# Sixteen units of the first projections as three products of fp32r parts, and one channel tile of the convolution summed on GpSimd

## What was changed

Four of the 20 units stay float32 products on the first input tiles, from weight tiles of their own (`EW`). The other sixteen are three products of parts: ScalarE writes the high part of the weights and of the input, GpSimd writes the low part of each weight tile (128x1024) and of each input tile (128x512), the latter work having been VectorE's during attention. For channel tile 0 of the convolution, ScalarE writes the 30 products of taps in pairs and GpSimd sums them with 14 additions of 128x1024; VectorE keeps 90 taps and adds GpSimd's two halves. The split of the convolution's output moves into the end of attention. The 12 later modulation sums of the opening move to `mix1`. The channel sum on TensorE comes one unit later. Below is the core of the diff.

```diff
+FIRST = 4
 RING = []
 for _name, _n in STREAM:
     if _name not in ("ada", "cakv"):
-        RING.append((_name, _n))
+        RING.append((_name, _n - FIRST if _name == "glu" else _n))
...
-        def dve_input_low(dve, i):
-
-            for k in range(2 * i, min(2 * i + 2, DT)):
-                nc.vector.tensor_tensor(h_lo[k], h_tiles[k], H1P[0][k], ALU.subtract).then_inc(s_hlow, 1)
+        def act_front_high(act, u):
+
+            slot = u % W_SLOTS
+            act.wait_ge(w_full[slot], 16 * (u // W_SLOTS + 1))
+            nc.scalar.activation(FHI[:, slot, :], W[:, slot, :], ACT.Copy).then_inc(f_whi, 1)
+
+        def pool_front_low(pool, u):
+
+            slot = u % W_SLOTS
+            pool.wait_ge(f_whi, u + 1)
+            nc.gpsimd.tensor_tensor(WR_LO[:, slot, :], W[:, slot, :], FHI[:, slot, :], ALU.subtract).then_inc(f_wlo, 1)
+
+        def pool_input_low(pool, k):
+
+            pool.wait_ge(f_used, k + 1 if k < DT - 1 else DT - 1 + FIRST)
+            pool.wait_ge(s_act, BASE["qkv"].act + k + 1)
+            nc.gpsimd.tensor_tensor(h_lo[k], h_tiles[k], H1P[0][k], ALU.subtract).then_inc(s_hlow, 1)
+
+        def act_tap_pair(act, n):
+
+            act.wait_ge(s_cv[0], 1 if n < 2 else max(2, n - 1))
+            for h in range(2):
+                t = 2 * n + h + 1
+                at = LEAD - CONV_K + t + 1
+                nc.scalar.activation(TPR[n % 2][:, h * S:(h + 1) * S], GLU[:, 0, at:at + S], ACT.Copy,
+                                     scale=prm("w_dw_conv", t)).then_inc(f_prod, 1)
+
+        def pool_tap_pair(pool, n):
+
+            pool.wait_ge(f_prod, 2 * n + 2)
+            if n > 1:
+                pool.wait_ge(s_cv[0], n)
+            nc.gpsimd.tensor_tensor(TACC, TPR[0] if n == 1 else TACC, TPR[n % 2], ALU.add).then_inc(s_cv[0], 1)
+
+        def pe_front_unit(pe, u, ev_wait):
+
+            slot = u % W_SLOTS
+            pe.wait_ge(f_wlo, u + 1)
+            pe.wait_ge(s_ev, ev_wait)
+            for k in range(DT):
+                if u == 0:
+                    pe.wait_ge(s_hlow, k + 1)
+                w_hi, w_lo = (a[:, slot, k * P:(k + 1) * P] for a in (FHI, WR_LO))
+                nc.tensor.matmul(psum[slot][:, :], w_hi, H1P[0][k], start=(k == 0), stop=False)
+                nc.tensor.matmul(psum[slot][:, :], w_hi, h_lo[k], start=False, stop=False)
+                last = nc.tensor.matmul(psum[slot][:, :], w_lo, H1P[0][k], start=False, stop=(k == DT - 1))
+            last.then_inc(unit_done, 1)
...
-                for u in range(W_SLOTS):
-                    if k == 0:
-                        pe.wait_ge(w_full[u], 16)
-                    last = nc.tensor.matmul(psum[u][:, :], W[:, u, k * P:(k + 1) * P], h_tiles[k], start=(k == 0),
+                for u in range(FIRST):
+                    if k == 0 and u == 0:
+                        pe.wait_ge(first_full, 16 * FIRST)
+                    last = nc.tensor.matmul(psum[u][:, :], EW[:, u, k * P:(k + 1) * P], h_tiles[k], start=(k == 0),
                                             stop=(k == DT - 1))
                     if k == DT - 1:
-                        last.then_inc(unit_done, 1)
+                        last.then_inc(f_used, 1)
+                if k < DT - 1:
+                    last.then_inc(f_used, 1)
             base = BASE["glu"]
-            for u in range(W_SLOTS, 8):
-                pe_unit(pe, "glu", 0, u, 0, 0, h_tiles, psum[u % 4][:, :], base.ev + u - 3).then_inc(unit_done, 1)
+            for u in range(4):
+                pe_front_unit(pe, u, base.ev + FIRST + u - 3)
             base = BASE["qkv"]
             for u in range(12):
-                pe_unit(pe, "qkv", 0, u, 0, 0, h_tiles, psum[u % 4][:, :], base.ev + u - 3).then_inc(unit_done, 1)
-                if u == 8:
+                pe_front_unit(pe, U0["qkv"] + u, base.ev + u - 3)
+                if u == 9:
                     for k in range(4):
-                        pe.wait_ge(s_cv[k], CONV_K)
+                        pe.wait_ge(s_cv[k], CONV_K if k else TAP_PAIRS + 2)
                         last = nc.tensor.matmul(psum[6][:, :], con("ones"), CV[:, k, :], start=(k == 0), stop=(k == 3))
                     last.then_inc(l_sum, 1)
-                if u == 9:
+                if u == 10:
...
+                act.wait_ge(f_h, k + 1)
+                nc.scalar.activation(H1P[0][k], h_tiles[k], ACT.Copy).then_inc(s_act, 1)
+                if k % 2:
+                    act_front_high(act, k // 2)
+
+            def gate(g):
+                if g < 2:
+                    act.wait_ge(f_used, DT - 1 + 2 * g + 2)
+                else:
+                    act.wait_ge(unit_done, 2 * (g - 2) + 2)
                     act.wait_ge(s_ev, base.ev + 2 * (g - 1))
                 nc.scalar.activation(SQ[:, 2 + g % 2, :], psum[2 * (g % 2) + 1][:, :], ACT.Sigmoid, bias=prm("b_in", 16 + g))\
                     .then_inc(s_glu, 1)
-                if g == 0:
-                    late_loads(act, 1)
+
+            line2 = BIG[0:H2, 44:46, :].rearrange("p a b -> p (a b)")
+            gate(0)
+            gate(1)
+            act.wait_ge(s_tap0, 2)
+            act.dma_start(scratch[1, 0:H2, :], line2[:, 0:LINE]).then_inc(s_line2, 16)
+            act.wait_ge(s_late, ADA_FIRST)
+            act_tap_pair(act, 0)
+            act_tap_pair(act, 1)
+            act_front_high(act, 4)
+            act_tap_pair(act, 2)
+            gate(2)
+            act_front_high(act, 5)
+            act_tap_pair(act, 3)
+            act_tap_pair(act, 4)
+            act_front_high(act, 6)
+            act_tap_pair(act, 5)
+            gate(3)
+            act_front_high(act, 7)
+            act_tap_pair(act, 6)
+            act_tap_pair(act, 7)
...
+                if j < 8:
+                    act_front_high(act, 8 + j)
+                if 8 + j < TAP_PAIRS:
+                    act_tap_pair(act, 8 + j)
+                if j == 9:
...
+        def act_conv_high(act, i):
+
+            if i < 2:
+                for k in (2 * i, 2 * i + 1):
+                    act.wait_ge(l_sq, ACTIVE + k + 1)
+                    nc.scalar.activation(CVP[0][k], CV[:, k, :], ACT.Copy).then_inc(l_sq, 1)
+
+        def dve_conv_low(dve, i):
+
+            if i < 2:
+                for k in (2 * i, 2 * i + 1):
+                    dve.wait_ge(l_sq, HIGH + k + 1)
+                    nc.vector.tensor_tensor(CVP[1][k], CV[:, k, :], CVP[0][k], ALU.subtract).then_inc(l_mean, 1)
...
-            late_modulation(dve, 0)
             gate(0)
-            taps_on(14, (0, 1))
             gate(1)
-            taps_on(10, (0, 15), (1, 1))
+            taps_on(12, (1, 1))
             gate(2)
-            taps_on(6, (0, 25), (1, 11), (2, 1))
+            taps_on(10, (1, 13), (2, 1))
             gate(3)
-            taps_on(14, (1, 17), (2, 7), (3, 1))
-            taps_on(10, (2, 21), (3, 15))
-            taps_on(6, (3, 25))
-
-            late_modulation(dve, 1)
+            taps_on(8, (1, 23), (2, 11), (3, 1))
+            taps_on(12, (2, 19), (3, 9))
+            taps_on(10, (3, 21))
+            for h in range(2):
+                dve.wait_ge(s_cv[0], TAP_PAIRS + h)
+                V.tensor_tensor(CV[:, 0, :], CV[:, 0, :], TACC[:, h * S:(h + 1) * S], ALU.add).then_inc(s_cv[0], 1)
...
-        EARLY = 3
+        EARLY = 0
 
 
         def group(g):
-            early = g in (0, 2, 4, 5, 6)
-            n = (0, 2, 4, 5, 6).index(g) if early else (1, 3, 7, 8, 9, 10, 11).index(g)
+            early = g in (0, 2)
+            n = (0, 2).index(g) if early else (1, 3, 4, 5, 6, 7, 8, 9, 10, 11).index(g)
...
+        TAP_PAIRS = (CONV_K - 1) // 2
+        TACC, *TPR = (BIG[:, a:a + 2, :].rearrange("p a b -> p (a b)") for a in (27, 29, 31))
+        EW = BIG[:, 0:8, :].rearrange("p a b -> p (a b)").rearrange("p (s d) -> p s d", s=FIRST)
+        FHI = rounded(60, 8, "FRONT_HI").rearrange("p a b -> p (a b)").rearrange("p (s d) -> p s d", s=W_SLOTS)
...
-            for j in range(W_SLOTS):
-                sp.dma_start(W[:, j, :], stream[j + SHIFT["glu"]]).then_inc(w_full[j], 16)
+            for j in range(FIRST):
+                sp.dma_start(EW[:, j, :], stream[AT_STREAM["glu"] - FIRST + j]).then_inc(first_full, 16)
...
-            late_loads(sp, 0)
+            for j in range(W_SLOTS):
+                sp.dma_start(W[:, j, :], stream[j + SHIFT["glu"]]).then_inc(w_full[j], 16)
...
-            pool.wait_ge(unit_done, U0["qkv"] + 2)
+            for k in range(DT):
+                if k % 2:
+                    pool_front_low(pool, k // 2)
+                pool_input_low(pool, k)
             toeplitz = bass.AP(tensor=scratch.tensor, offset=P - 1, ap=[[LINE, H1], [-1, P], [1, S]])
-            pool.dma_start(rows[0:H1], toeplitz).then_inc(s_rows, 16)
-            pool.wait_ge(s_rows, 16)
-            pool.wait_ge(s_late, ADA_FIRST)
-            pool.dma_start(BIAS1[:, :, :], rows[0:H1].rearrange("h p m -> p h m")).then_inc(s_bias, 16)
```

(57 more changed lines are left out.)

## The computation

```python
mod = c_act @ w_ada[l] + b_ada[l]
h = rms_norm(x, g_pre_mix[l]) * (1.0 + sc_m) + sh_m

z = h @ w_in + b_in
q, k, v, glu_a, glu_b, gate_a, gate_b = jnp.split(z, splits, axis=-1)
a = chunked_rel_attention(q, k, v, rel_bias) @ w_attn_o
u = glu_a * jax.nn.sigmoid(glu_b)
u = causal_dwconv(u, w_dw, b_dw)                # 31 taps, 512 channels
u = jax.nn.silu(layer_norm(u, g_ln, b_ln))
cb = u @ w_conv_o + b_conv_o
y = jax.nn.sigmoid(gate_a) * a + jax.nn.sigmoid(gate_b) * cb
```

## Where the time went without the edit

| | before |
|---|---|
| median time | 2305.51 us |
| the profiled execution's own time | 2307.59 us |
| its span in the profile | 2305.8 us |
| TensorE matmul busy | 2217.7 us (96%) |
| VectorE busy | 1188.2 us (52%) |
| GpSimd busy | 1213.4 us (53%) |
| ScalarE busy | 716.8 us (31%) |
| chain that ended last | PE 76%, POOL 12%, issue 6%, DVE 4% |

### Its profile

How to read it: one execution, slowest core, us unless ns; L and a number is a source line. 1 busy time by engine, 2 the same in 40 slices (tenths; PEclk the granted TensorE clock), 3 DMA queues, 4 the chain that set the end, 5 groups by cost and what they waited for, 6 DMA issues and landing times.

```text
span 2305.8 us, 40079 instructions
## 1 busy us (share of the span) xinstructions
PE 2217.7 (96%) x16072; PEld 1702.5 (74%) x16072; DVE 1188.2 (52%) x1726; ACT 716.8 (31%) x1285; POOL 1213.4 (53%) x682
## 2 busy tenths in 40 slices
PE   6999999999999999989889998999999999999999
PEld 2446777788888757779886675667887777888887
DVE  7985854655540267764335525664227547555500
ACT  3125012433320147543333225771001232323200
POOL 0018987388887500000005454567777447877776
PEclk9999999999999999999999999999999999999999
DMA  8461533323232232220001240002324212322232
GB/s 326 146 208 46 225 140 110 108 98 100 91 100 91 92 136 79 77 95 5 5 4 56 91 155 28 2 2 82 98 95 135 84 45 92 100 94 98 93 99 100
DMA packets 64768, 220.73 MB, mean 96 GB/s; under 512 B 6898, under 2 KB 9083, under 8 KB 64627
## 3 DMA queue, kind: packets, MB, share of 16 engines
q1 hardware_dynamic: 50448, 179.81, 23.5%
q10 hardware_dynamic: 9986, 24.82, 3.0%
q0 software_dynamic: 4192, 14.06, 1.8%
HBM read 213.09 MB, written 11.86 MB: 98 GB/s over the span
## 4 chain that ended last, share of the span: by engine, by line
PE 76%; POOL 12%; issue 6%; DVE 4%; DMA 1%; ACT 1%; POOLq 0%; SPq 0%; DVEq 0%; ACTq 0%
PE banks L492 14%; PE banks L493 13%; PE banks L494 13%; PE banks L409 6%; POOL WH L445 5%; POOL WL_A L448 4%; PE banks L1832 3%; PE banks L1787 3%; PE banks L2068 2%; PE banks L2069 2%; PE banks L2070 2%; PE banks L652 2%; PE banks L668 2%; PE banks L705 2%; PE banks L1418 1%
## 5 line engine op out<-in xcount | busy, mean ns | idle before, releaser
L445 POOL TENSOR_TENSOR WH<-W,ZERO 128x1024 fp32r<-128x1024 f32 x218 | 423.8, 1944 | 343.0 <-PE banks L494 277.2
L448 POOL TENSOR_TENSOR WL_A<-W,WH 128x1024 fp32r<-128x1024 f32 x162 | 407.1, 2513 | 12.8
L492 PE MATMUL banks<-HF,WH 128*128 128x512 f32 x704 | 275.9, 392 | 1.3 <-DVE HF L2795 1.3
L493 PE MATMUL banks<-HF,WH 128*128 128x512 f32 x704 | 273.9, 389 | 0.0
L494 PE MATMUL banks<-HF,WL_A 128*128 128x512 f32 x704 | 273.9, 389 | 0.0
L482 POOL TENSOR_TENSOR WH<-W,ZERO 128x1024 fp32r<-128x1024 f32 x20 | 41.2, 2058 | 282.0 <-DVEq L393 203.9
L493 PE MATMUL banks<-HR,WH 128*128 128x512 f32 x416 | 163.0, 392 | 0.0
L492 PEld LDWEIGHTS banks<-HF,WH 128*128 128x128 f32 x704 | 132.2, 188 | 29.4 <-DVE HF L2795 1.7
L494 PEld LDWEIGHTS banks<-HF,WL_A 128*128 128x128 f32 x704 | 132.2, 188 | 27.7
L493 PEld LDWEIGHTS banks<-HF,WH 128*128 128x128 f32 x704 | 132.2, 188 | 27.2 <-issue 0.2
L448 POOL TENSOR_TENSOR WL_C<-W,WH 128x1024 fp32r<-128x1024 f32 x56 | 141.2, 2522 | 4.4
(11 more groups left out here) (466 smaller groups left out, 5039.5 us busy)
## 6 DMA issues: line engine op xcount, KB each, us to landing
W<-stream SPq DMA_DIRECT2D x312, 512.0 KB, 3.4
BIG<-stream ACTq DMA_DIRECT2D x30, 512.0 KB, 6.1
BIG<-stream SPq DMA_DIRECT2D x20, 512.0 KB, 6.7
bias_rows<-bias_lines POOLq DMA_DIRECT2D x1, 4096.0 KB, 21.9
BIG<-bias_rows POOLq DMA_DIRECT2D x1, 2816.0 KB, 14.3
X<-x_t SPq DMA_DIRECT2D x2, 1024.0 KB, 7.4
bias_rows<-bias_lines POOLq DMA_DIRECT2D x1, 2048.0 KB, 15.8
BIG<-bias_rows POOLq DMA_DIRECT2D x1, 2048.0 KB, 11.4
```

Of the source, the lines that this page charges most:

```text
L445: nc.gpsimd.tensor_tensor(WH[:, half, :], W[:, slot, :], ZERO[:, 0:1].to_broadcast([P, D]), ALU.add)\
L448: nc.gpsimd.tensor_tensor(WL[stage][half], W[:, slot, :], WH[:, half, :], ALU.subtract)\
L492: nc.tensor.matmul(out_ap, w_hi, hi, start=start, stop=False)
L493: nc.tensor.matmul(out_ap, w_hi, lo, start=False, stop=False)
```

## Timing with the edit

The kernel now needs 2.4% more time.

The changed kernel takes 2363.06 us (median of 2 runs, 2361.22 to 2364.91) against 2305.51 us: a ratio of 1.0244, 95% interval 1.0216 to 1.0272, so 57.6 us slower.

A forecast was written before the change was run, and what follows sets the result against it. VectorE's taps, taking turns with GpSimd's operations, were to bound the opening and start attention 32 us later. With 5 us for mix1: 2305.5 + 32 + 5 = 2342 us, range 2300 to 2364 us.

The forecast's parts named there:

- The main cause: Opening: VectorE's taps and GpSimd's operations take turns, so the channel sum starts near 185 us and attention 32 us later.
- TensorE's saving: Opening: units of three products pass in 5.44 us instead of 6.9 us, saving 23 us if nothing else were late.
- The price of one GpSimd operation: Beside the taps: each of 26 GpSimd operations of 128x1024 costs VectorE about 2.0 us, 52 us in all.
- The thirty taps given away: VectorE's convolution: thirty taps fewer at 0.742 us save 22 us, so undisturbed it would end near 120 us.
- Ahead of the taps: First modulation sums: GpSimd's 8 input parts and 4 weight parts beside them cost VectorE another 10 to 15 us.
- The channel sum was forecast near 185 us: TensorE's sum over convolution channels: starts near 185 us behind VectorE's taps, while TensorE could be there near 140 us.
- VectorE's two additions: Behind VectorE's taps: two additions more, named beside the 22 us saved, with no time of their own.
- 18 us were forecast to the end of the projections: After the channel sum's start: two units of 5.44 us and two channel sums of 3.43 us, attention starting near 204 us.
- Attention was said to stay as it is: Attention, after the opening: its own length unchanged, only its start later, near 204 us instead of 171.5 us.
- The 12 modulation sums moved there: In mix1: the moved sums hold up GpSimd's splits, an estimated 5 us.

## Looking back

### Why the prediction was right, and where its sizes were off

The forecast was a slower kernel, 2342 us in a range of 2300 to 2364 us; 2363 us was measured. The direction and the main cause are right, the size was 20 us short. That the measured time still lies in the range, 1 us below its upper end, is luck, and being slower by over 2%, as it came, had been given a chance of 0.27 against 0.71 for within 2%.

**The main cause.** VectorE's taps (both sources in SBUF) and GpSimd's two-source operations on SBUF take turns. The change put 26 GpSimd operations of 2.4 us beside 90 taps. The taps then kept VectorE busy for 117.7 us, where the pace of before makes it 61.1 us, and TensorE's sum over the convolution's channels, which waits for the last of them, started at 194.7 us instead of 143.9 us. With those GpSimd operations cut to 8 columns the taps took 63.9 us, and the kernel 2317.9 us: 46 of the 57 us were theirs. Taking only the additions of tap pairs away gave 32 us back.

**TensorE's saving.** The forecast was that three products of parts pass in 5.44 us against 6.9 us in float32, 23 us over sixteen units, and that they would not be seen because TensorE waits. So it was. Where TensorE had its inputs, from 130 to 155 us, the trace has 112 products in 25 us, about 5.4 us for a unit of 24. But it idled for 32.3 us just ahead of the channel sum, and before that for 3.6 and 11.7 us, each time until VectorE had emptied a bank, an operation that stands behind taps in VectorE's order.

**The price of one GpSimd operation.** It was put at 2.0 us of VectorE's time, 52 us for 26. The taps' excess was 56.6 us, 2.2 us each. This term held nearly. The forecast had it from the kernel before, where a VectorE operation of 0.74 us took 1.95 us behind a running GpSimd one: it read 0.4 us of overlap there, and so 2.4 less 0.4 us. But there VectorE's operation ended 0.55 us after GpSimd's (1909.25 against 1908.70 us), so only 0.2 us of its 0.74 us overlapped, and that reading gives 2.2 us. The Trainium skill (SBUF — State Buffer, "Who interferes with whom") says that a VectorE instruction with two SBUF inputs contends with a GpSimd instruction that reads SBUF, and (in "SBUF: two separate sides") that the one that comes later fully blocks; the trace agrees, with taps of 2.64 us in place of 0.74 us. Being blocked for one whole instruction does not cover the longest tap, though, which took 24.8 us through ten GpSimd operations.

**The thirty taps given away.** They were worth 20 us (0.68 us each), and the 14 additions that replaced them cost more: without 13 of them the kernel took 32 us less. (That kernel leaves out most of channel tile 0's sum.) With channel tile 0 back on VectorE, all 120 taps there, it took 2355.1 us, about 10 us less, although TensorE then waited 24.7 us for one of GpSimd's low parts.

**Ahead of the taps.** The forecast was 10 to 15 us, from GpSimd's parts beside the modulation sums. 14.6 us was measured, but for another reason at first: ScalarE, which works in order, waited 13.7 us for the load of the first weight tile, and the next input tiles waited behind it; TensorE idled for 11.4 us. The forecast did not look at where that high part stands in ScalarE's order. With that high part moved behind the sixth input tile, the opening was still 8.4 us later than before, now by the contention that the forecast named: modulation sums of 1.22 us took 2.28 us beside GpSimd's input parts. The kernel took 2357.9 us, about 5 us less.

**The terms that were too small.** Four of them make up the missing 20 us: 10 ahead of the channel sum, 3 for TensorE's clock, 5 in attention and 4 in and behind mix1, less about 1 us that came back later and about 1 us of rounding. The channel sum was forecast near 185 us and came at 194.7 us: 2 us of this lie ahead of the first tap. From the first tap on, the forecast has 118 us to it (66 us undisturbed and 52 us of waiting), and it took 126.5 us: the waiting was 5 us longer, the thirty taps fewer brought 20 us, not 22 us, and VectorE's two additions, which were named but given no time, took 1.4 us. After it, 18 us were forecast to the end of the projections, and it took 20.8 us, because TensorE's granted clock had fallen to half in its idle time: the channel sum's 3.43 us became 6.47 us. Attention was said to stay as it is, but its first GpSimd scaling came 8.1 us after the last projection, against 4.9 us before (171.4 to 176.3 us); the chain there has ScalarE's table load and four activations of the convolution's output, 3.8 us, which had moved behind the last unit. From there to mix1 it took another 1.9 us more (38.6 against 36.7 us), at a granted clock of 0.87 against 0.95. No run takes these 5 us apart.

**mix1.** The 12 modulation sums moved there were put at 5 us, for holding up GpSimd's splits. 9.2 us were lost: 2.5 us in mix1, for which no run shows the cause alone, and 6.7 us behind it, since the last four sums stood on VectorE ahead of the low part that the next stage's products wait for: 4.6 us for the sums, and the rest while TensorE ran at a granted clock of 0.50 after the wait. With these four made behind the low part, that stretch took 18.9 us instead of 25.2 us, and the kernel 2357.5 us, about 4 us less, with intervals that overlap.

### What to carry to other kernels

Work that goes from VectorE to GpSimd is only off-loaded if the two can run side by side: with both sources of a VectorE operation in SBUF, price a GpSimd operation on SBUF as time taken from VectorE, and add the two engines' times instead of taking the longer. Look for an engine that works in order before adding to it: a part made early can stand in front of the work that sets the pace, waiting for its own load. And of work moved to "a stage with room", the last piece belongs behind the operation that the next stage waits for, not ahead of it.

### What the runs showed of the hardware

- Of the two engines that take turns, the one that waits does not always wait for one operation only. One tap of 0.74 us lasted 24.8 us, through ten GpSimd operations that followed each other. In the other direction a GpSimd low part of 2.4 us lasted 32.8 us, and one of 8 columns 16.5 us, beside taps without a gap between them (with channel tile 0 back on VectorE, and with GpSimd's work cut to 8 columns).
- All eight taps of over 4 us, in five kernels, began while GpSimd issued a transfer of its own (at 119.8 and 136.3 us in the changed kernel). With those issues moved behind the low parts, none of the 90 taps took over 2.91 us. Such a tap waited through the GpSimd operations that followed the issue back to back, and ended 0.5 to 0.6 us after the last of them: 3.6 us with one, 7.8 to 8.3 us with three of 128x1024, 13.1 us with five, 24.8 us with ten, and 0.74 us where none followed. The 13.1 us are the second tap with the high parts or the modulation sums moved: there the sixth operation came 0.18 to 0.25 us late, and the tap got its turn in that gap. Why the issue decides it was not tested; from 81 to 89 us GpSimd's operations follow each other just as closely, and every tap waits for one only.
- Not every VectorE operation waits. One with a source in a bank of PSUM (output of a gate, 128x512) took its usual 0.74 us at 90.63 us, inside a GpSimd addition that ran from 90.12 to 92.93 us; the one behind it, with its tile in SBUF, took 1.81 us instead of 0.55 us.
- Waiting is inside the instruction's duration: VectorE reads as busy for all but 0.04 of the 50 us between 105 and 155 us, while it does less than before. The median of the taps' line, 741 ns, shows nothing; mean and maximum do.
- TensorE idled from 162.4 to 194.7 us; its granted clock was 0.50 (1.2 GHz) between 186 and 194 us, and back at 1.00 (2.4 GHz) between 202 and 216 us:

```profile
186.00:194.00 8.00, 0.00 (x0) 0.00 (x0) 6.68 (x10) 0.00 (x0) 0.00 (x0) 0.50 0.00 0
194.00:202.00 8.00, 7.31 (x13) 3.53 (x14) 1.40 (x3) 0.00 (x0) 0.00 (x0) 0.61 0.00 0
202.00:216.00 14.00, 13.56 (x53) 9.53 (x51) 7.55 (x8) 5.50 (x8) 4.56 (x3) 1.00 0.11 39
```

These are the changed kernel's stretches: window, length, busy us (and instructions) of TensorE, its weight loads, VectorE, ScalarE and GpSimd, then the granted clock, the DMA share and GB/s.
